# Order of a finished sum's addition and square against the weight split and the modulation step, in the down stretch of a feed-forward

### What does this kernel compute?

```python
D_MODEL, SEQ, D_FF = 1024, 256, 2816

def rmsnorm(x, gain):
    y = x * lax.rsqrt(jnp.mean(x * x, axis=-1, keepdims=True) + NORM_EPS)
    return y * gain

def swiglu(u, wg, wu, wd):
    return (jax.nn.silu(u @ wg) * (u @ wu)) @ wd

def first_block(...):
    for l in range(DEPTH):
        mod = (cond @ ada_w[l] + ada_b[l]).reshape(B, 3 * N_SUB, D_MODEL)[:, None]
        u = modulate(rmsnorm(h, norm_ffn1[l]), mod[:, :, 0], mod[:, :, 1])
        h = h + 0.5 * (1.0 + mod[:, :, 2]) * swiglu(u, ffn1_wg[l], ffn1_wu[l], ffn1_wd[l])
        ...
```

### Which lines change?

In each turn of the down stretch, on ACT and on VectorE alike, the square or addition of the sum that ended in the grain before is moved ahead of the turn's split and modulation step. The number of instructions and their sizes stay, as do the additions and squares after the last turn.

```diff
@@ act_program, ffn
         for n in range(FT):
-            split(first + 2 * FT + n + 1 + AHEAD)
-            ada(act.ada.turns(rate_of(("down", f, n))))
             for d in range(KT - 1):
                 if SUMMED[d] == n - 1:
                     square(d)
+            split(first + 2 * FT + n + 1 + AHEAD)
+            ada(act.ada.turns(rate_of(("down", f, n))))
         square(KT - 1)
@@ dve_program, ffn
         for n in range(FT):
-            split(first + 2 * FT + n + 1 + AHEAD)
-            ada(dve.ada.turns(rate_of(("down", f, n))))
             for d in range(KT - 1):
                 if SUMMED[d] == n - 1:
                     add(d)
+            split(first + 2 * FT + n + 1 + AHEAD)
+            ada(dve.ada.turns(rate_of(("down", f, n))))
         add(KT - 1)
```

### What does the profiler show before the change?

The page is one execution under the profiler, slowest core; times in us unless marked ns, Lnnn a source line. Parts: engine busy times, 40 slices in busy tenths (PEclk is TensorE's granted clock), DMA queues, the critical chain, the costliest instruction groups (busy, mean ns, idle before and its releaser), DMA issues.

```text
span 1974.4 us, 38148 instructions
## 1 busy us (share of the span) xinstructions
PE 1924.0 (97%) x15902; PEld 1881.0 (95%) x15902; DVE 1499.2 (76%) x2287; ACT 1065.5 (54%) x1712; POOL 175.8 (9%) x182
## 2 busy tenths in 40 slices
PE   7999999999999999999999999999999999999998
PEld 6999999899999999999899999999999999999998
DVE  7767787887787777878877787878777777788553
ACT  5644655474546544654664455465644455557453
POOL 0000012120011000022211000000210000002000
PEclk9999999999999999999999999999999999999999
DMA  9778575557785777666567865566587765555552
GB/s 379 281 258 320 185 261 203 203 207 259 268 318 212 264 276 262 217 226 224 208 248 281 300 224 197 192 206 234 199 284 275 269 223 195 200 208 189 194 193 107
DMA packets 83837, 466.40 MB, mean 236 GB/s; under 512 B 9424, under 2 KB 9552, under 8 KB 44496
## 3 DMA queue, kind: packets, MB, share of 16 engines
q1 hardware_dynamic: 48544, 334.98, 47.0%
q10 hardware_dynamic: 35120, 128.99, 18.4%
HBM read 462.88 MB, written 1.05 MB: 235 GB/s over the span
## 4 chain that ended last, share of the span: by engine, by line
PE 56%; DVE 9%; ACT 5%; issue 1%; POOL 0%; DVEq 0%; ACTq 0%
PE bank L737 55%; DVE low L1914 3%; ACT high L1334 2%; DVE ada_ring L1889 1%; PE bank L1135 1%; DVE u_split L1963 1%; DVE v L1956 0%; ACT full L1473 0%; DVE h L2060 0%; DVE region L2421 0%; ACT sil L1481 0%; DVE rope_t L2101 0%; ACT L1481 0%; DVE sil L2106 0%; ACT v L1355 0%
## 5 line engine op out<-in xcount | busy, mean ns | idle before, releaser
L1914 DVE TENSOR_TENSOR low<-ring,high 128x1024 fp32r<-128x1024 f32 x616 | 751.6, 1234 | 295.7 <-issue 179.5
L737 PE MATMUL bank<-u_split,high 128*128 128x256 f32 x5664 | 741.2, 280 | 9.2 <-DVE u_split L1963 5.1
L737 PEld LDWEIGHTS bank<-u_split,high 128*128 128x128 f32 x5664 | 691.9, 188 | 17.5 <-DVE u_split L1963 7.6
L1334 ACT ACTIVATE high<-ring 128x1024 fp32r<-128x1024 f32 x616 | 618.0, 1045 | 77.7 <-PE bank L737 51.2
L737 PE MATMUL bank<-u_split,low 128*128 128x256 f32 (+1 forms) x2832 | 410.2, 278 | 0.0
L737 PEld LDWEIGHTS bank<-u_split,low 128*128 128x128 f32 (+1 forms) x2832 | 362.9, 188 | 0.4
L1889 DVE SCALAR_TENSOR_TENSOR ada_ring<-ada_ring,cond 128x1024 f32<-128x1024 f32 x242 | 302.5, 1250 | 0.0
L737 PE MATMUL bank<-hid,high 128*128 128x256 f32 x2112 | 269.2, 277 | 0.0
L737 PEld LDWEIGHTS bank<-hid,high 128*128 128x128 f32 x2112 | 253.8, 188 | 0.0
L1533 ACT ACTIVATE sil<-bank 128x256 f32<-128x256 f32 x107 | 41.2, 385 | 199.5 <-PE bank L737 199.4
L737 PE MATMUL bank<-hid,low 128*128 128x256 f32 x1056 | 148.1, 277 | 0.0
(11 more groups left out here) (240 smaller groups left out, 2073.7 us busy)
## 6 DMA issues: line engine op xcount, KB each, us to landing
ring<-stream SPq DMA_DIRECT2D x302, 1024.0 KB, 5.8
ada_ring<-ada ACTq DMA_DIRECT2D x240, 512.0 KB, 4.5
region<-ada SPq DMA_DIRECT2D x6, 1024.0 KB, 12.9
ring<-stream SPq DMA_DIRECT2D x4, 640.0 KB, 4.8
region<-na_bias ACTq DMA_DIRECT2D x2, 1024.0 KB, 5.2
ring<-stream SPq DMA_DIRECT2D x4, 512.0 KB, 4.5
cst<-const SPq DMA_DIRECT2D x1, 1600.0 KB, 8.3
cond<-cond SPq DMA_DIRECT2D x2, 512.0 KB, 6.5
```

The costliest lines, as they stand in the source:

```text
L737: return pe.e.matmul(out, lhs, rhs, start=start, stop=stop, skip_group_check=True)
L1334: act.e.activation(hi, src, ACT.Copy).then_inc(*act.done(("high", n)))
L1914: dve.e.tensor_tensor(lo, src, hi.bitcast(F32), ALU.subtract).then_inc(*dve.done(("low", n)))
```

### How long did it take before?

| | |
|---|---|
| time, median of 3 runs | 1975.79 us (1975.63 to 1977.26) |
| the profiled execution's own time, its span | 1976.52 us, 1974.4 us |
| TensorE matmul busy | 1924.0 us, 97% |
| VectorE busy | 1499.2 us, 76% |
| ACT busy | 1065.5 us, 54% |
| granted TensorE clock, mean | 0.997 |
| split of one grain: ACT high, VectorE low | 1045 ns, 1234 ns |
| one dot product of the modulation, VectorE | 1250 ns |
| one addition to h on VectorE, one square on ACT | 478 ns, 418 ns |

### What was predicted before the run?

TensorE was taken to bound the kernel where the change acts, with 0.0 us idle before its down products. Terms summed to 0 to -0.5 us over six feed-forwards, giving 1975.6 us, between 1974.4 and 1977.2.

### Did it help?

About level: a run takes 0.25% more time than it did.

The change made the kernel slower: 1980.41 us against 1975.61 us (medians of 20 runs each), ratio 1.0025 with a 95% interval of 1.0015 to 1.0035, that is 3.0 to 6.9 us. The forecast was 1975.6 us, no change. Single runs scatter widely, 1972.2 to 1982.2 us before and 1975.3 to 1989.0 us after, and the profiled execution of the changed kernel is one of its shortest: 1975.76 us, span 1973.8 us. Its span is therefore no measure of the loss; its stages are.

A forecast was written before the change was run, and what follows sets the result against it.

The forecast's parts named there:

- the worst turn: Down stretch, fourth sum, closing on its grain's last product: high and low parts some 1.5 us later, 2 us remain.
- That chain: After the fourth sum: addition 0.48, square 0.42, high part 1.05, low part 1.23 us in sequence; 2 us remain before grain 13.
- The room on VectorE: Down stretch: ring refill starts 1.5 us later, but a 2.72 us turn has room for split and dot product, 2.4 us.
- The rival: Weight ring: later slot release starves TensorE about 1 us in each of six stretches, or once at a norm; 1981 us; slower 0.04.
- The end of the stretch: Last sum, addition, square, norm keep their order; VectorE already idles 0.18 and 0.77 us; at most 0.1 us in one feed-forward.

The follow-up runs named there:

- a repetition: The changed kernel run once more, unaltered, for a second trace, against the kernel before: ratio 1.0020 (1.0006 to 1.0035).

### Why was the prediction wrong?

**The main cause that was found.** In the second feed-forward VectorE's round for one sum lasts longer than a sum. The round is three low parts, two dot products of modulation, the addition, two low copies and 1.2 us of waiting for ACT; this is the only one of the six whose follower wants two high copies (ACT) and two low ones (VectorE) of the new h after each of the fourth to sixth sum. In the kernel before, its fourth to seventh addition started at 563.50, 571.99, 580.40 and 588.87 us, 8.4 to 8.5 us apart, while TensorE closes a sum every 7.5 us (2.75 grains of 2.72 us). In the order of the kernel before (the old order) that lag, which grew by some 3 us from the first of them to the last, fell on the additions, which nobody needs before the end. In the new order the next weights stand behind the late addition, its square and the copies, and TensorE waits for them: 1.8 us in three places of the changed kernel's trace. The second feed-forward took 185.1, 185.3 and 186.9 us in the new order and 183.3, 183.4, 183.6 and 184.8 us in the old (all but for a few us at the faster of TensorE's two paces, 113.1 and not 117.3 ns for a matmul at one granted clock), 2.0 us more in the mean. TensorE's own down stretch in it, from the start of the first to that of the last group of products, took 60.6, 61.0 and 62.3 us against 58.9 us in each of the four. With the modulation step taken out of VectorE's way in that stretch from turn 9 on, and the new order kept, it took 58.9 us again and TensorE's waits were gone.

**What of the loss this explains.** About 2 of the 4.9 us measured (3.0 to 6.9; a repetition gave 4.0, 1.2 to 6.9). The first feed-forward holds a second part. There too the high part now stands behind the addition, and in all six traces with the new order on both engines VectorE met a modulation load that had not landed (0.3 to 1.7 us), in none of the four with the old; TensorE then stood idle 0.28 to 0.97 us in three of them. At TensorE's slow pace the last square came later as well, TensorE stood 2.03 us for it in place of 0.63 us, and the granted clock was at half after it: the next stage's first product started 1.6 to 1.8 us later than in the kernel before (one trace against three); at the fast pace the last addition stood at 205.7 us in the mean of four traces against 205.0 us in the only one of the old order. As an estimate from these traces, 0.7 to 1.8 us.

The remaining 1 to 2 us aren't settled, and as a time neither part stands clear of noise: the new order in the second stretch alone measured 1.0006 (0.9991 to 1.0021), in the first alone 1.0000 (0.9984 to 1.0015), in all but the second 1.0023 (1.0006 to 1.0041). No trace shows a loss in the third to sixth down stretch, but for the third of the kernel whose modulation step was put off into it. Whole feed-forwards at TensorE's slower pace add 2 to 6 us to single executions in either order; the first ran at it in three of four traces with the old order there, and in one of six with the new (in another at its end), so what the order does to the pace, and the pace to the comparison, stays open.

**Where the argument failed.** The prediction took as the worst turn the one whose sum closes last in its grain, and worked it out in the fourth feed-forward: addition, square, high part, low part one after another from the moment the sum closes, with 2 us to spare. That chain holds there; the fourth took 181.2 us before and 181.0 to 181.1 us changed. The failed step is to carry it to all six. In the second, two copies (0.89 us) come between square and high part, and the addition itself starts 3.0 us after its sum has closed: in the changed kernel the high part of the fourth sum's turn started at 563.85 us and was wanted at 564.63.

**The room on VectorE.** The prediction held that a turn of 2.72 us has room for VectorE's split and dot product. True of the two alone (2.4 us), but over a sum the second feed-forward also holds 0.5 us of addition, 1.1 us of low copies and 1.2 us in which VectorE waits for ACT. The rows that say so were in the trace of the kernel before: additions 8.4 us apart, against sums of 7.5.

**The order of the modulation.** Unforeseen too: the third sum's addition in that stretch pulls the outstanding modulation products. Ahead of the turn's own step it pulls two instead of one, and the stretch gets 17 dot products instead of 16. With that sum alone put back, TensorE's waits after the fifth sum stayed and the feed-forward took 184.9 us, so this is not the whole. A late load adds to it: TensorE stood idle 1.69 us after VectorE had waited 2.07 us for one.

**The rival.** The prediction's way to the slower side, at 1981 us, was a later release of the weight ring's slots and transfers that meet, which would leave TensorE without weights. Its time came within 1 us of the 1980.41 us measured, by luck: late modulation loads took part, but no trace shows TensorE waiting for a late weight load in a down stretch; it waited for the split.

**The end of the stretch.** The prediction read from the fourth and fifth feed-forward that VectorE stands ready for the last addition, so that the order changes nothing there. That held in the third to sixth. In the first and the second VectorE can reach the last addition some 2.5 us after its sum has closed, in the old order too: with the old order and TensorE at its fast pace the first ended at 205.0 us, and TensorE stood idle 2.68 us at the norm for the last square, where about 0.6 us is usual. The order changed this wait: at the slow pace it was 0.63 us in the kernel before and 2.03 us with the new order.

**The range.** Three runs of the kernel before, 1975.63 to 1977.26 us, stood for its scatter; twenty ran from 1972.2 to 1982.2, and its median was 1975.61, 1976.95, 1976.99 and 1978.80 us on four occasions. The range, 1974.4 to 1977.2, was too narrow even for no change. That is apart from the loss, which was measured against the kernel before run beside the changed one.

### What carries over to other kernels?

Before work that waits for a result is moved ahead of work that feeds the busiest engine, compare the period of the helper's whole round with the period of that engine, in each stage by itself: where the helper is slower, its lag falls on whatever stands last in its queue, and that should be what nobody waits for. A stage with additional followers (copies, forced catch-up steps) has to be costed by its own rows. And where single runs scatter by more than the effect, compare stages of several traces rather than their spans.

### What did the runs show of the hardware that was not expected?

TensorE had two paces at one granted clock of 1.00: 796 or 767 matmuls of 128 x 256 in 90 us without a pause, 113.1 or 117.3 ns each. It mostly kept one over a whole feed-forward, and in three traces of the same program the first was slow each time and the others fast. In the changed kernel's second down stretch the pace turned from fast to slow at a wait, from 1.98 to 2.05 us for 16 matmuls (in the second trace it did so too, and turned back at the next wait):

```profile
579.81 1.52 PE L737 MATMUL bank<-hid,high 128*128 128x256 f32 x12
...
583.46 1.58 PE L737 MATMUL bank<-hid,high 128*128 128x256 f32 x12
584.87 0.87 PE L737 MATMUL bank<-hid,low 128*128 128x256 f32 x6
585.58 2.05 PE L737 MATMUL bank<-hid,high 128*128 128x256 f32 x16
```

What sets it was not tried. The Trainium skill (TensorE: Matmul & The Clock Gate, Back-to-back issue gap) has the spacing of sustained matmuls set by matmul and weight load together; no run here tells which of them differs.

The granted clock fell to half (the level of 1.2 GHz) for 3.4 us after short waits. At the norm behind the first feed-forward it did so in each of the seven traces in which TensorE had stood idle 2.0 to 3.4 us for the last square, twice as long in one of them, and in none of the four in which it had stood about 0.6 us. From the start of the last products of the norm's sum of squares to the follower's first product it took 3.4 us at the full clock and 4.0 to 4.2 us with one such fall.
